# Linear attention: the running sums of the decays made once as 32 rows and loaded per head, in place of four products a head

## Chip, core and metric

The kernel runs on one core of a Trainium2 chip. The metric is the device time of one execution in microseconds (us).

## The reference

Two layers over 512 tokens of width 1024. The first is a gated linear attention with 8 heads of width 128, the second a dilated attention; each is followed by a mixture of experts (32 experts, two per token) and a per-layer embedding. The change lies in the first layer. What matters of it:

```
g = jnp.cumsum(g, axis=-1)
decay = jnp.exp(jnp.where(causal, g[..., :, None] - g[..., None, :], -jnp.inf))
kk = jnp.einsum('bhnid,bhnjd->bhnij', k, k)
a = jnp.where(strict, beta[..., :, None] * kk * decay, 0.0) + jnp.eye(DN_CHUNK)
...
attn = jnp.einsum('bhnid,bhnjd->bhnij', q, k) * decay
q_g = q * jnp.exp(g)[..., None]
```

So each head needs its running sums G of the log decays twice: with tokens down the partitions (a column) and along the free axis (a row, the same on all partitions), to form the differences G_i - G_j, and the row again for exp(G).

## The kernel before

The 512 tokens are four tiles of 128 (`NT`), and the kernel uses chunks of 128 tokens. The layer is the function `delta` (from line 695). Each engine has its own program, in order, and waits on semaphores. The programs run through:

- **gates** (`gates_sums` L552, `gates_scalar` L560, `gates_vector_sums` L624): the log decays `glog` of all 8 heads (128 tokens x 4 tiles x 8 heads), their running sums by one product with the triangle `upto`, and exponentials of these. TensorE puts these small products between the projections of the first head.
- **`keys(h)` for each head.** TensorE (L810): eight projections of the next head's queries, sums of squares of this head (L70, L71), the four decay products (L823), eight projections of the next head's keys, then the products of keys with keys (L831), keys with queries (L833) and a transposition (L836). VectorE (L997): the convolutions of the next head (L970, L973), the difference (L1009), its clips at 0 from both sides (L1012, L1013), the copy of the next head's decays (`decays`, L995), the scaling of queries and keys (L1017, L1019), which the products wait for, and the products with decays and gates (L1024 to L1033). ScalarE (L1156): logarithms and exponentials, among them exp of the row (`eGrow`, L1168).
- **The inverses.** SyncE exports 32x32 blocks of L of each head to DRAM (`export`, L1236). When four heads are exported they are gathered into one tile (L1247), GpSimd inverts them (`invert_blocks`, L673), SyncE stores the blocks in DRAM (`scatter`, L1249) and loads them back per head (`inverse`, L1260). The store of the first four heads stands in SyncE's program ahead of the export of head 6; behind that come the first half of the output weights (L1272) and the inverses of heads 0 and 1 (L1267).
- **`recur(h)` for each head** (TensorE L845): joins the blocks of the inverse (L857 is the first use of a loaded inverse), and runs the recurrence over the four tiles, with the projections of later heads' values and gates in between.

SyncE's program is one list (from L1279): loads, 16 stores of zeros into the DRAM tensor of the inverses, then a loop over heads of export and weights, then what is above. GpSimd's program (L1211) is some small sums, two memsets of the tile `Tb`, and the two inversions.

The decay products are these, with `glogB` the head's decays copied over 128 columns:

```
for t in range(NT):
    last = pe.matmul(tile(bank[5], t), k.glogB[:, t, :], k.upto, start=True, stop=True)
last.then_inc(s.grow, 1)
```

After the layer come the experts, with weights streamed from DRAM through a ring of slots, and then the second layer.

Of the kernel before, what the change touches and what calls it, by code (L numbers as in the profile page):

```python
# [15 lines left out]
F32 = mybir.dt.float32  # L16
# [7 lines left out]
P = 128  # L24
D = 1024
SEQ = 512
NT = SEQ // P
# [374 lines left out]
def gate_semaphores(k):  # L402
    g = norm_semaphores(k, "dg")
    (g.ident, g.gain, g.diag, g.spread, g.raw, g.row, g.divided, g.first_half) = (
        k.sem(f"dg_{name}") for name in ("ident", "gain", "diag", "spread", "raw", "row", "divided", "first_half"))
    odd_semaphore(k, g, "dg")
    g.x = [(k.sem(f"dg_x{t}"), 16) for t in range(NT)]
    (g.early, g.late, g.cb, g.ab, g.eb, g.shifted, g.es, g.ln, g.eA, g.glog, g.sums, g.eG, g.diff, g.steps,
     g.acts, g.consts, g.parts, g.cleared, g.part_even, g.part_odd, g.folds) = (
        k.sem(f"dg_{name}") for name in  # L410
        ("early", "late", "cb", "ab", "eb", "shifted", "es", "ln", "eA", "glog", "sums", "eG", "diff", "steps",
         "acts", "consts", "parts", "cleared", "part_even", "part_odd", "folds"))
    return g
# [138 lines left out]
def gates_sums(pe, k, g):  # L552

    pe.wait_ge(g.glog, 1)
    glog = k.glog[:, :, :].rearrange("p t h -> p (t h)")
    pe.matmul(k.bank[3][:, 0:NT * HEADS], k.upto, glog, start=True, stop=True)
    pe.matmul(k.bank[3][:, NT * HEADS:2 * NT * HEADS], k.ones, glog, start=True, stop=True).then_inc(g.sums, 1)


def gates_scalar(act, k, g):  # L560
# [18 lines left out]
    act.wait_ge(g.sums, 1)  # L579
    act.activation(k.eG[:, :, :].rearrange("p t h -> p (t h)"), k.bank[3][:, 0:NT * HEADS],  # L580
# [74 lines left out]
def delta_semaphores(k):  # L655
    s = Net()
    (s.proj_qk, s.proj_vz, s.conv, s.conv_v, s.cstep, s.sil, s.sil_v, s.sil_z, s.sq, s.ssq, s.grow, s.gB,
     s.clip, s.ln, s.rn, s.qkn, s.grams, s.turned, s.dec, s.eg, s.kt, s.L, s.A, s.qg, s.vstep, s.zeroed,
     s.exported, s.blocks, s.init, s.inv, s.flipped, s.returned, s.tok, s.v_turned, s.X, s.Xs, s.Y, s.Vs,
     s.Z, s.Ts, s.kS, s.r, s.u, s.us, s.dS, s.St, s.o, s.osq, s.oss, s.ln_o, s.rn_o, s.og_step, s.og, s.low, s.olow, s.w_late) = (  # L660
         k.sem(f"dn_{name}") for name in
            ("proj_qk", "proj_vz", "conv", "conv_v", "cstep", "sil", "sil_v", "sil_z", "sq", "ssq", "grow",
             "gB", "clip", "ln", "rn", "qkn", "grams", "turned", "dec", "eg", "kt", "L", "A", "qg", "vstep",
             "zeroed", "exported", "blocks", "init", "inv", "flipped", "returned", "tok", "v_turned",
             "X", "Xs", "Y", "Vs", "Z", "Ts", "kS", "r", "u", "us", "dS", "St", "o", "osq", "oss", "ln_o",
             "rn_o", "og_step", "og", "low", "olow", "w_late"))
    s.qk_landed = [k.sem(f"dn_qk_landed{i}") for i in range(2)]
    s.vz_landed = [k.sem(f"dn_vz_landed{i}") for i in range(2)]
    s.inverse = [k.sem(f"dn_inverse{i}") for i in range(2)]
    return s  # L670
# [24 lines left out]
def delta(k, loads, following):  # L695
# [21 lines left out]

    low, high = slice(0, P // 2), slice(P // 2, P)
# [9 lines left out]
    with nc_block(k) as block:  # L728

        @block.tensor  # L730
        def _(pe):
# [78 lines left out]
            def keys(h, rest):  # L810
# [8 lines left out]
                pe.wait_ge(s.gB, h + 1)  # L819
                wait(pe, s.eg, h)  # L820
                wait(pe, s.clip, 2 * h)
                for t in range(NT):
                    last = pe.matmul(tile(bank[5], t), k.glogB[:, t, :], k.upto, start=True, stop=True)  # L823
                last.then_inc(s.grow, 1)
# [137 lines left out]
        def _(dve):  # L962
# [30 lines left out]
            def decays(h):  # L993

                dve.tensor_copy(k.glogB[:, :, :], bcast(head_of(k.glog, h), 2, P)).then_inc(s.gB, 1)  # L995

            def keys(h):  # L997
# [10 lines left out]
                dve.wait_ge(s.grow, h + 1)  # L1008
                dve.tensor_tensor(k.dif[:, :, :], four(bank[5][:, :]), bcast(head_of(k.G, h), 2, P),  # L1009
# [4 lines left out]
                if h + 1 < HEADS:  # L1014
                    decays(h + 1)
# [97 lines left out]
            decays(0)  # L1113
# [14 lines left out]
        def _(act):  # L1128
# [27 lines left out]
            def keys(h):  # L1156
# [11 lines left out]
                act.activation(k.eGrow[:, :], bank[5][:, :], ACT.Exp).then_inc(s.eg, 1)  # L1168
# [41 lines left out]
        @block.gpsimd  # L1210
        def _(pool):  # L1211
            gates_pool(pool, k, g)
            pool.memset(k.Tb[:, :], 0.0).then_inc(s.init, 1)
            pool.wait_ge(s.init, 1)
            pool.memset(k.Tb[:, 0:BLOCK * BLOCK:BLOCK + 1], 1.0).then_inc(s.init, 1)
            for group in range(2):
                invert_blocks(pool, k, s, group)

        @block.sync
        def _(sp):  # L1220
            per = P // BLOCK

            def weights(h, what, between=None):
# [10 lines left out]
                sp.dma_start(dst, src).then_inc(landed[h % 2], 16)  # L1234

# [50 lines left out]
            for h in range(HEADS - 1):  # L1286
                if h == HEADS - 2:
# [1684 lines left out]
def build(nc, t, out):  # L2972
    with ExitStack() as ctx:
# [116 lines left out]
        with phase():  # L3090
# [54 lines left out]
            k.w_out = t["a_w_out"][0].rearrange("(h p) n -> p h n", p=P)  # L3145
            k.L_blocks = nc.dram_tensor("L_blocks", (2, 64, BLOCK * BLOCK), F32, kind="Internal").ap()
# [22 lines left out]
            k.dif, k.glogB = (four(part(at, 1)) for at in (9, 10))  # L3169
# [134 lines left out]
```

## Time and profile before

| | us |
|---|---|
| median of 3 runs | 1705.66 |
| lowest and highest run | 1704.07, 1707.74 |
| the profiled execution, its own time | 1707.62 |
| its span in the trace | 1705.8 |

The profile is of one execution; its durations are to be held against 1707.62. Engines are called PE (TensorE matmul), PEld (its weight load), DVE (VectorE), ACT (ScalarE), POOL (GpSimd) and SP (SyncE). In a timeline each row gives the start and the length in us, the engine, the line, the operation, the tile written and those read, the shapes and how many instructions were merged; idle time just before it and what ended it stand in brackets. A matmul of float32 shows as two records. Matmuls are pipelined, so a merged row is longer than the distance to the next one, and the distance is what counts. Tiles are named by the buffer they lie in, so most of this layer's are `ring`, and `bank` is PSUM.

### The profile page before, as it was taken

What the parts mean: (1) busy time and instruction counts of PE and PEld (TensorE: products, weight loads), DVE (VectorE), ACT (ScalarE), POOL (GpSimd) and SP (SyncE); (2) the same over time, 40 slices, a digit from 0 to 9 for tenths busy, and PEclk for the clock granted to TensorE, in tenths of its full rate; (3) what the DMA queues carried; (4) which work ended last, traced back from release to release, by engine and by line L of the source; (5) the groups of instructions that cost most, each with busy time, mean ns of one, the idle gap of its engine ahead of it and who ended that gap; (6) DMA issues with size and microseconds to landing.
All of it is one profiled execution on the core that took longest, in us unless ns stands there. A gap on an engine that the chain in (4) does not pass through costs nothing.

```text
span 1705.8 us, 20410 instructions
## 1 busy us (share of the span) xinstructions
PE 1667.0 (98%) x7512; PEld 794.5 (47%) x7512; DVE 702.2 (41%) x1562; ACT 450.0 (26%) x686; POOL 135.3 (8%) x190
## 2 busy tenths in 40 slices
PE   8999999999999999998999999999999999999998
PEld 5555555544343434343355564555344343433343
DVE  5778444414333434342333113366244343434241
ACT  5667233312101010010034716653110101101020
POOL 0036610000000000000000101100000000000000
PEclk9999999999999999999999999999999999999999
DMA  9121432397999999999981020049999999999951
GB/s 291 53 78 41 126 87 75 116 371 282 428 426 427 427 426 426 428 428 427 413 319 50 1 81 26 1 198 376 376 427 426 427 426 427 427 427 428 424 205 42
DMA packets 90939, 481.48 MB, mean 282 GB/s; under 512 B 22896, under 2 KB 40048, under 8 KB 64112
## 3 DMA queue, kind: packets, MB, share of 16 engines
q1 hardware_dynamic: 86256, 472.03, 68.4%
q0 software_dynamic: 4608, 8.40, 1.3%
q8 instruction: 53, 0.87, 0.2%
q14 instruction: 22, 0.18, 0.0%
HBM read 476.73 MB, written 12.06 MB: 287 GB/s over the span
## 4 chain that ended last, share of the span: by engine, by line
PE 62%; DMA 10%; SPq 2%; DVE 1%; ACT 1%; issue 0%; POOL 0%; POOLq 0%; DVEq 0%
PE bank L2271 20%; PE bank L2308 11%; DMA ring<-in_w 9%; PE bank L2779 6%; PE bank L2253 6%; PE bank L1586 5%; PE bank L1424 2%; SPq L2569 2%; PE bank L1461 2%; PE bank L2150 1%; PE bank L1596 1%; PE bank L1839 1%; PE bank L373 1%; PE bank L1464 1%; PE bank L2282 1%; DMA xg<-rows,index 1%
## 5 line engine op out<-in xcount | busy, mean ns | idle before, releaser
L2271 PE MATMUL bank<-ring,xT 128*64 128x512 f32 x2040 | 460.2, 597 | 16.4 <-DMA ring<-in_w 15.6
L2202 DVE TENSOR_TENSOR H<-H,bank 128x512 f32<-128x512 f32 x240 | 154.0, 683 | 291.8 <-PE bank L2253 291.8
L2271 PEld LDWEIGHTS bank<-ring,xT 128*64 128x64 f32 x2040 | 139.7, 136 | 279.9 <-issue 259.9
L2308 PE MATMUL bank<-ring,sg 128*64 128x512 f32 x1008 | 223.4, 595 | 1.1 <-DMA ring<-in_w 0.6
L2308 PEld LDWEIGHTS bank<-ring,sg 128*64 128x64 f32 x1008 | 70.4, 137 | 130.5 <-issue 124.5
L778 PE MATMUL bank<-ring,ring 128*128 128x512 f32 x256 | 129.9, 604 | 0.0
L2779 PE MATMUL bank<-ring,ring 128*128 128x512 f32 x256 | 110.5, 592 | 0.0
L2362 ACT ACTIVATE sg<-bank 128x512 f32<-128x512 f32 x32 | 19.1, 597 | 344.3 <-PE bank L2282 344.3
L2253 PE MATMUL bank<-high,Sb 128*128 128x512 f32 x240 | 106.8, 445 | 0.0
L2192 DVE SCALAR_TENSOR_TENSOR low<-bank,weight_now,high 128x512 fp32r<-128x512 f32 x60 | 45.1, 751 | 135.5 <-ACT high L2373 132.4
L741 PE MATMUL bank<-ring,ring 128*128 128x512 f32 x224 | 98.4, 592 | 0.0
L2373 ACT ACTIVATE high<-bank,weight_now 128x512 fp32r<-128x512 f32 x60 | 41.2, 687 | 212.4 <-PE bank L2308 212.2
L2253 PE MATMUL bank<-low,Sb 128*128 128x512 f32 x240 | 95.2, 397 | 0.0
L2136 POOL DMA_INDIRECT xg<-rows,index x32 | 31.9, 997 | 781.7 <-DVE index L2119 711.2
L1586 PE MATMUL bank<-ring,ring 128*128 128x512 f32 x192 | 85.8, 593 | 0.0
L2253 PEld LDWEIGHTS bank<-high,Sb 128*128 128x128 f32 x240 | 45.3, 189 | 78.9 <-issue 73.0
L2360 ACT ACTIVATE sg<-bank,slot_rstd 128x512 f32<-128x512 f32 x32 | 22.0, 688 | 223.8 <-PE bank L2271 223.8
L2779 PEld LDWEIGHTS bank<-ring,ring 128*128 128x128 f32 x256 | 48.3, 190 | 59.3 <-issue 59.3
L2165 DVE TENSOR_TENSOR sg<-sg,bank 128x512 f32<-128x512 f32 x32 | 22.0, 687 | 108.5 <-PE bank L2271 108.5
L741 PEld LDWEIGHTS bank<-ring,ring 128*128 128x128 f32 x224 | 41.6, 190 | 47.4 <-issue 47.4
L1586 PEld LDWEIGHTS bank<-ring,ring 128*128 128x128 f32 x192 | 35.3, 190 | 37.2 <-issue 36.8
L973 DVE SCALAR_TENSOR_TENSOR ring<-bank,conv_w,ring 128x511 f32<-128x511 f32 (+2 forms) x69 | 51.6, 748 | 2.2
(364 smaller groups left out, 1970.5 us busy)
## 6 DMA issues: line engine op xcount, KB each, us to landing
ring<-in_w SPq DMA_DIRECT2D x172, 2048.0 KB, 27.6
ring<-in_w SPq DMA_DIRECT2D x18, 1024.0 KB, 41.1
ring<-in_w_heads SPq DMA_DIRECT2D x15, 1024.0 KB, 7.3
ring<-in_w SPq DMA_DIRECT2D x26, 512.0 KB, 7.9
ring<-in_w_ple_gate SPq DMA_DIRECT2D x4, 2048.0 KB, 25.3
ring<-in_w SPq DMA_DIRECT2D x4, 1536.0 KB, 8.6
ring<-in_w_kv SPq DMA_DIRECT2D x3, 2048.0 KB, 19.9
ring<-in_b_w_q SPq DMA_DIRECT2D x3, 2048.0 KB, 19.3
```

Source lines behind the costliest of these rows:

```text
L741: m = pe.matmul(bank[j][:, :], w[:, c, j, :], k.xnT[:, c, :], start=(c == 0), stop=(c == DC - 1))
L778: m = pe.matmul(bank[j][:, :], w[:, c, j, :], k.xnT[:, c, :], start=(c == 0), stop=(c == DC - 1))
L973: ins = dve.scalar_tensor_tensor(out[:, n:], x[:, 0:SEQ - n], tap(CONV - 1 - n), out[:, n:], ALU.mult, ALU.add)
L1424: last = pe.matmul(bank[(j + 2) % 4][:, tokens], w[:, c, :], k.xnT[:, c, tokens], start=(c == 0), stop=(c == DC - 1))
L1586: last = pe.matmul(bank_of(n)[:, :], w[:, c, :], k.xhT[:, c, :], start=(c == 0), stop=(c == DC - 1))
L2192: dve.scalar_tensor_tensor(low, k.bank[2 + n][:, :], k.weight_now[:, 0:1], high, ALU.mult, ALU.subtract).then_inc(s.low, 1)
L2202: dve.tensor_tensor(out, out, k.bank[6 + j % 2][:, :], ALU.add).then_inc(s.added, 1)
L2253: last = pe.matmul(k.bank[6 + j % 2][:, :], k.Sb[:, t * P:(t + 1) * P], part, start=(m == 0), stop=(m == 1))
L2271: last = pe.matmul(out[e * SLOTS:(e + 1) * SLOTS, :], k.xT[:, at, e * SLOTS:(e + 1) * SLOTS], rows, start=(at == 0), stop=(at == DC - 1))
L2308: last = pe.matmul(k.bank[2 + n][e * SLOTS:(e + 1) * SLOTS, :], k.hT[:, c, e * SLOTS:(e + 1) * SLOTS], w[:, e, :], start=(c == 0), stop=(c ...
L2373: act.activation(parts_of(k, n)[0], k.bank[2 + n][:, :], ACT.Copy, scale=k.weight_now[:, 0:1]).then_inc(s.high, 1)
L2779: last = pe.matmul(k.bank[j % 2][:, :], k.xnT[:, c, t * P:(t + 1) * P], w[:, c, :], start=(c == 0), stop=(c == DC - 1))
```

## The change

The running sums of all heads are made once more as rows: one product of `glog` (as 32 columns, four tiles by eight heads) with the triangle gives 32 rows of 128. ScalarE copies them to SBUF, GpSimd stores them in a DRAM tensor `G_rows` as 8 heads x 512, waits for that, and loads the row of head 0, repeated over the 128 partitions, into `k.row`. For heads 1 to 7 SyncE loads the row when ScalarE has made the exponential of the head before. VectorE's difference and ScalarE's exponential read `k.row` in SBUF in place of bank 5. The copies `decays` and the four products a head go. `k.row` has the place that `glogB` had.

```diff
 def gates_sums(pe, k, g):
-    pe.matmul(k.bank[3][:, NT * HEADS:2 * NT * HEADS], k.ones, glog, start=True, stop=True).then_inc(g.sums, 1)
+    pe.matmul(k.bank[3][:, NT * HEADS:2 * NT * HEADS], k.ones, glog, start=True, stop=True)
+    pe.matmul(k.bank[4][0:NT * HEADS, 0:P], glog, k.upto, start=True, stop=True).then_inc(g.sums, 1)
 def gates_scalar(act, k, g):
     act.wait_ge(g.sums, 1)
+    act.activation(k.row_parts, k.bank[4][0:NT * HEADS, 0:P], ACT.Copy).then_inc(g.rows, 1)
 def delta(k, loads, following):
+    row_of = lambda h: k.G_rows[h:h + 1, :, :].to_broadcast([P, NT, P])
...
         # TensorE, keys(h)
-                pe.wait_ge(s.gB, h + 1)
-                wait(pe, s.eg, h)
-                wait(pe, s.clip, 2 * h)
-                for t in range(NT):
-                    last = pe.matmul(tile(bank[5], t), k.glogB[:, t, :], k.upto, start=True, stop=True)
-                last.then_inc(s.grow, 1)
...
         # VectorE
-            def decays(h):
-
-                dve.tensor_copy(k.glogB[:, :, :], bcast(head_of(k.glog, h), 2, P)).then_inc(s.gB, 1)
...
-                dve.wait_ge(s.grow, h + 1)
-                dve.tensor_tensor(k.dif[:, :, :], four(bank[5][:, :]), bcast(head_of(k.G, h), 2, P),
+                dve.wait_ge(*((s.row, 16 * h) if h else (s.first_row, 16)))
+                dve.tensor_tensor(k.dif[:, :, :], k.row[:, :, :], bcast(head_of(k.G, h), 2, P),
                                   ALU.subtract).then_inc(s.vstep, 1)
...
-                if h + 1 < HEADS:
-                    decays(h + 1)
...
-            decays(0)
...
         # ScalarE, keys(h)
-                act.activation(k.eGrow[:, :], bank[5][:, :], ACT.Exp).then_inc(s.eg, 1)
+                act.activation(four(k.eGrow[:, :]), k.row[:, :, :], ACT.Exp).then_inc(s.eg, 1)
...
         # GpSimd
             gates_pool(pool, k, g)
+            pool.wait_ge(g.rows, 1)
+            pool.dma_start(k.G_rows.rearrange("h t n -> t h n"), k.row_parts).then_inc(s.stored, 16)
+            pool.wait_ge(s.stored, 16)
+            pool.dma_start(k.row[:, :, :], row_of(0)).then_inc(s.first_row, 16)
             pool.memset(k.Tb[:, :], 0.0).then_inc(s.init, 1)
...
         # SyncE
+            def row(h):
+
+                sp.wait_ge(s.eg, h)
+                sp.dma_start(k.row[:, :, :], row_of(h)).then_inc(s.row, 16)
...
             for h in range(HEADS - 1):
+                row(h + 1)
                 if h == HEADS - 2:
...
+            k.row_parts = k.vz[0:NT * HEADS, 1, 1, 0:P]
+            k.G_rows = nc.dram_tensor("G_rows", (HEADS, NT, P), F32, kind="Internal").ap()
...
-            k.dif, k.glogB = (four(part(at, 1)) for at in (9, 10))
+            k.dif, k.row = (four(part(at, 1)) for at in (9, 10))
```

## Rows read from the trace of the kernel before

**Rows 1.** Timeline of PE, the decay products of two heads in turn.

```profile
74.44 1.05 PE L823 MATMUL bank<-triangles,ring 128*128 128x128 f32 x8
75.33 7.03 PE L741 MATMUL bank<-ring,ring 128*128 128x512 f32 x16
...
92.22 1.05 PE L823 MATMUL bank<-triangles,ring 128*128 128x128 f32 x8
```

**Rows 2.** Waits of PE up to 400 us: total us, times, longest us.

```profile
PE bank L876 <- DVE ring L1076: 0.4, 1, 0.4
PE bank L70 <- DVE sq_low L76: 0.2, 1, 0.2
```

**Rows 3.** Timeline of all engines, head 3.

```profile
94.59 0.68 DVE L1009 TENSOR_TENSOR ring<-bank,G 128x512 f32<-128x512 f32 x1
...
95.98 0.42 DVE L995 COPY ring<-glog 128x512 f32<-128x512 f32 x1
...
96.82 0.58 ACT L1168 ACTIVATE rnorm<-bank 128x512 f32<-128x512 f32 x1
...
96.92 0.68 DVE L1019 TENSOR_TENSOR ring<-ring,rnorm 128x512 f32<-128x512 f32 x1
...
100.25 0.75 DVE L970 TENSOR_SCALAR ring<-bank,conv_w 128x512 f32<-128x512 f32 x1 [2.66 <-PE bank L741]
```

**Rows 4.** Timeline of SyncE's queue, from the export of head 3 on.

```profile
104.70 1.73 SPq L1242 DMA_DIRECT2D L_blocks<-ring  x4
...
158.71 2.19 SPq L1258 DMA_DIRECT2D inverses<-Tb  x4
...
167.85 0.51 SPq L1267 DMA_DIRECT2D ring<-inverses  x1
```

**Rows 5.** Timeline of POOL: first and last step of each inversion.

```profile
113.10 0.52 POOL L685 TENSOR_TENSOR ring<-Lb,Tb 64x31 f32<-64x31 f32 x1 [106.33 <-DMA Lb<-L_blocks]
...
156.23 2.00 POOL L692 COPY Lb<-Tb 64x1024 f32<-64x1024 f32 x1
182.91 0.25 POOL L685 TENSOR_TENSOR ring<-Lb,Tb 64x31 f32<-64x31 f32 x1 [24.68 <-DMA Lb<-L_blocks]
...
220.88 1.94 POOL L692 COPY Lb<-Tb 64x1024 f32<-64x1024 f32 x1
```

**Rows 6.** DMA issues at 167.85 us: KB, us to landing.

```profile
ring<-inverses SPq DMA_DIRECT2D x1, 256.0 KB, 9.1
```

**Rows 7.** Timeline of PE, first use of a loaded inverse.

```profile
177.58 0.44 PE L857 MATMUL bank<-ring,ring 32*32 32x32 f32 x16
```

**Rows 8.** Timelines of DVE in head 5 and of POOL in both inversions.

```profile
130.15 0.68 DVE L1009 TENSOR_TENSOR ring<-bank,G 128x512 f32<-128x512 f32 x1
...
133.16 1.16 DVE L1017 SCALAR_TENSOR_TENSOR ring<-ring,rnorm 128x512 f32<-128x512 f32 x1
...
134.90 1.06 POOL L689 TENSOR_TENSOR Tb<-Tb,ring 64x256 f32<-64x256 f32 x1
...
201.86 0.73 POOL L689 TENSOR_TENSOR Tb<-Tb,ring 64x256 f32<-64x256 f32 x1
```

**Rows 9.** Timeline of all engines, gates and head 0.

```profile
29.50 0.20 ACT L580 ACTIVATE eG<-bank 128x32 f32<-128x32 f32 x1
...
41.26 0.68 DVE L1009 TENSOR_TENSOR ring<-bank,G 128x512 f32<-128x512 f32 x1
...
43.59 0.69 DVE L1019 TENSOR_TENSOR ring<-ring,rnorm 128x512 f32<-128x512 f32 x1
...
46.65 1.05 PE L831 MATMUL bank<-ring 128*128 128x128 f32 x8
```

**Rows 10.** The line whose transfers GpSimd issues: ns min/median/max, then landing.

```profile
L2136 POOL DMA_INDIRECT xg<-rows,index x32: 988/988/1196, 407.9 to 1578.9; - x32
...
DMA to landing us min/median/max: 4.2/10.5/11.8
```

**Rows 11.** Busy time by stretch: five engines, then granted clock, DMA share, GB/s.

```profile
36.00:37.00 1.00, 1.00 (x3) 0.39 (x3) 0.69 (x1) 1.00 (x3) 0.00 (x0) 1.00 1.24 269
```

**Rows 12.** The same view, a stretch with a stall of PE.

```profile
404.00:414.00 10.00, 8.76 (x48) 4.34 (x48) 6.59 (x28) 4.20 (x8) 1.20 (x1) 1.00 0.19 65
```

More of the change, by code:

```diff
@@ L408, in gate_semaphores @@
     (g.early, g.late, g.cb, g.ab, g.eb, g.shifted, g.es, g.ln, g.eA, g.glog, g.sums, g.eG, g.diff, g.steps,
-     g.acts, g.consts, g.parts, g.cleared, g.part_even, g.part_odd, g.folds) = (
+     g.acts, g.consts, g.parts, g.cleared, g.part_even, g.part_odd, g.folds, g.rows) = (
         k.sem(f"dg_{name}") for name in
         ("early", "late", "cb", "ab", "eb", "shifted", "es", "ln", "eA", "glog", "sums", "eG", "diff", "steps",
-         "acts", "consts", "parts", "cleared", "part_even", "part_odd", "folds"))
+         "acts", "consts", "parts", "cleared", "part_even", "part_odd", "folds", "rows"))
     return g
@@ L656, in delta_semaphores @@
     s = Net()
-    (s.proj_qk, s.proj_vz, s.conv, s.conv_v, s.cstep, s.sil, s.sil_v, s.sil_z, s.sq, s.ssq, s.grow, s.gB,
+    (s.proj_qk, s.proj_vz, s.conv, s.conv_v, s.cstep, s.sil, s.sil_v, s.sil_z, s.sq, s.ssq,
      s.clip, s.ln, s.rn, s.qkn, s.grams, s.turned, s.dec, s.eg, s.kt, s.L, s.A, s.qg, s.vstep, s.zeroed,
      s.exported, s.blocks, s.init, s.inv, s.flipped, s.returned, s.tok, s.v_turned, s.X, s.Xs, s.Y, s.Vs,
-     s.Z, s.Ts, s.kS, s.r, s.u, s.us, s.dS, s.St, s.o, s.osq, s.oss, s.ln_o, s.rn_o, s.og_step, s.og, s.low, s.olow, s.w_late) = (
+     s.Z, s.Ts, s.kS, s.r, s.u, s.us, s.dS, s.St, s.o, s.osq, s.oss, s.ln_o, s.rn_o, s.og_step, s.og, s.low, s.olow, s.w_late,
+     s.stored, s.row, s.first_row) = (
          k.sem(f"dn_{name}") for name in
-            ("proj_qk", "proj_vz", "conv", "conv_v", "cstep", "sil", "sil_v", "sil_z", "sq", "ssq", "grow",
-             "gB", "clip", "ln", "rn", "qkn", "grams", "turned", "dec", "eg", "kt", "L", "A", "qg", "vstep",
+            ("proj_qk", "proj_vz", "conv", "conv_v", "cstep", "sil", "sil_v", "sil_z", "sq", "ssq",
+             "clip", "ln", "rn", "qkn", "grams", "turned", "dec", "eg", "kt", "L", "A", "qg", "vstep",
              "zeroed", "exported", "blocks", "init", "inv", "flipped", "returned", "tok", "v_turned",
              "X", "Xs", "Y", "Vs", "Z", "Ts", "kS", "r", "u", "us", "dS", "St", "o", "osq", "oss", "ln_o",
-             "rn_o", "og_step", "og", "low", "olow", "w_late"))
+             "rn_o", "og_step", "og", "low", "olow", "w_late", "stored", "row", "first_row"))
     s.qk_landed = [k.sem(f"dn_qk_landed{i}") for i in range(2)]
```

## Prediction

> **What bounds the kernel now.** I read the stretch that the change touches, the linear-attention layer up to some 380 us, and there first TensorE in order of time. In the loop over heads (`keys`) TensorE starts a head's four decay products at 74.44 and the next head's at 92.22, a period of 17.78 us [rows 1]. Inside it instructions follow each other without a gap: the product group at 74.44 is followed by a projection at 75.33, so the four products take 0.89 us of TensorE's time (the 1.05 us in the row is the length of the pipelined group). The list of what TensorE waited for says the same: behind the first loads, there is 0.4 us and 0.2 us [rows 2]. So in this stage TensorE sets the time, and a product that it needn't make is time saved, as long as nothing else is late next.
>
> Two views show what could be. The first is one head on all engines [rows 3]. VectorE subtracts at 94.59, copies the decays for the next head at 95.98, scales queries and keys, and then idles 2.66 us before 100.25 for the key projection. That is the slack against a TensorE that comes 0.89 us sooner.
>
> The second is the side path by way of DRAM. After head 3 SyncE exports four blocks of L at 104.70, GpSimd inverts four heads from 113.10, SyncE stores the inverses at 158.71, and the second load of the first head's inverse is issued at 167.85 [rows 4, 5] and lands 9.1 us later [rows 6], at 176.95. TensorE uses it at 177.58 [rows 7]. This is the row on which the forecast rests: the path arrives only 0.6 us before it is needed, and its start moves with head 3, not with head 7.
>
> **The change, part by part.**
>
> *Four products a head go.* 8 x 0.89 = 7.1 us of TensorE before `recur(0)`, 4 x 0.89 = 3.56 before head 3's products of keys that the first export needs. *One product is added* in `gates_sums`, between projections: two passes at 0.89/8 = 0.11, so 0.22 us on the path. TensorE would reach its use at 177.58 - 7.1 + 0.2 = 170.7.
>
> *The inverse path* starts 3.56 - 0.22 = 3.3 us sooner, so its load would land at 173.6, and TensorE would wait 2.9 us or more in `recur(0)`. Nothing hides this: TensorE's program is in order, and the projections that it could do meanwhile stand behind the wait. From head 4 to head 7 the saving is thus lost again.
>
> *The subtraction changes its operand* from PSUM to SBUF, so both its inputs are in SBUF, while GpSimd works. GpSimd took 156.23 + 2.00 - 113.10 = 45.1 us for the first four heads, beside a busy VectorE, and 220.88 + 1.94 - 182.91 = 39.9 us for the same instructions later [rows 5]. Beside GpSimd the subtraction with its PSUM operand stays at 0.68 us, where the instruction at 133.16, with two SBUF operands, takes 1.16 instead of 0.68; GpSimd's own step of 256 elements at 134.90 takes 1.06, and 0.73 in the second group [rows 3, 8]. So a subtraction from SBUF costs GpSimd some 0.33. It meets GpSimd in heads 5 and 6 only (head 4's, one period after 94.59, is at 112.37, ahead of 113.10): 0.66. Also VectorE's work in head 6 comes 7 x 0.89 - 0.22 = 6.0 us sooner and GpSimd 3.3, so one to three more of such instructions fall on GpSimd's end: 0.33 to 1.0. The copies that go give back something. I take 1.0 in all; ends are 0 (the copies give all back) and 1.7. The load then lands, and TensorE resumes, at 174.6.
>
> The Trainium skill (SBUF — State Buffer, Who interferes with whom) holds that of two such instructions the later one is blocked for the whole of the other. By that each meeting would cost the 0.68 of the other instruction; the trace doesn't agree, the row has 0.33.
>
> *The first row.* GpSimd waits for the copy of the new product by ScalarE, stores 16 KB, waits for that, loads 256 KB. The copy takes the place of the activation at 29.50 [rows 9] and, like it, 0.20; with the product ahead of it it ends near 29.95. The only transfers that GpSimd issues now are the indirect loads, 4.2 us to landing at the least, 10.5 at the median [rows 10]. Two of them: 38.4 at the least, 51.0 by the medians. The subtraction can start at 41.5 (41.26 plus the product), and could be late by 1.9 us: 46.65 - 0.89 + 0.22 = 46.0 is when TensorE wants the scaled keys, and from the subtraction to those are 43.59 + 0.69 - 41.26 = 3.0 us, 2.6 without the copy [rows 9]. So up to 43.4 it costs nothing. The medians are of 512 KB under a full stream of weights; here the DMA engines are full too (share 1.24 at 36 us [rows 11]), but with 16 KB and 256 KB I take 5 us each, 40 us, nearest to the low end. No cost, ends 0 and 7.6. The Trainium skill (DMA: Bandwidth & Descriptors, Anatomy of one DMA — SWDGE (gpsimd) path) gives 2.0 us plus bytes at 436 GB/s; by that, as an estimate, the row lands at 34.6, and the cases below in which it is late fall away.
>
> *Edits at nothing, and their cover.* The seven other row loads are issued by SyncE once the decay exponential of the head before is done, 96.82 + 0.58 = 97.4 [rows 3]; behind that wait stands the export, which waits until 104.70 anyway [rows 4], and the load is needed at 112.37, 15 us later, where the slowest of these loads shown took 9.1 [rows 6]. GpSimd's clearing of its tile stands behind the two new waits, but is wanted at 113.10 only. ScalarE's copy pushes its exponentials by 0.4, covered by the projections on TensorE; without that cover 0.4, once. The decay copy that goes (0.42) is VectorE's, off the path. The exponential that reads SBUF has 2 us of room.
>
> *Sum.* TensorE resumes at 174.6 in place of 177.58: 3.0 us saved, ends 177.58 - 173.6 = 4.0 and, with 1.7, 2.3. All that follows, weight stream included, is started by events behind `recur(0)` and moves along. A stall of 4 us brings no slower clock: in 404 to 414, where TensorE is busy 8.76 of 10 us, the granted clock is 1.00, which is 2.4 GHz [rows 12]. The profiled execution took 1707.6 (span 1705.8 and 1.8 around it): 1704.6. The median of the runs lies 2.0 lower: **1702.7 us**.
>
> **The rivals.** *Full gain.* The inverse isn't waited for, and 7.1 - 0.2 = 6.9 us stay: 1698.8. It needs the 18.7 us from GpSimd's end (158.23) to the landing (176.95) to shrink by 4; the 9.1 us of the load stand behind a large load that was queued ahead of it, which is for it, but nothing in the change moves that. 10%.
>
> *GpSimd blocked for whole instructions.* Two subtractions and two of the others in head 6 hold it for 0.68 each [rows 8]: 2.7 in place of 1.0, TensorE resumes at 176.3, 1.3 us are saved, 1704.4. For it: 5.2 us more in the first inversion than in the second; against it: the 0.33. 11%. It is what the rule of the Trainium skill named above (SBUF — State Buffer) would make of these meetings.
>
> *First row somewhat late*, landing between 43.4 and 46.4: each us late is a us lost, since head 3 and the inverses move with head 0. A landing at 45 leaves 1.4 us, 1704.3. 10%.
>
> *Slower by the first row.* One mechanism: store and load on GpSimd's queue at the pace of the medians. From a landing at 46.4 the 3.0 us are gone; at 51.0 it is 7.6 - 3.0 = 4.6 us slower, 1710.3. For it: full DMA engines until some 40 us; against it: the sizes. 5%.
>
> That the change doesn't do what it says would need the products' time to be filled by another wait in the loop; the idle 2.66 us on VectorE speak against it. It's in the forecast's low end.
>
> **How the numbers follow.** The forecast, 1701.7 to 1703.4 by its ends, has 64%. A measurement of this kernel can tell about 0.2% (3.4 us, 1702.25) from no change. Faster by more: the full gain's 10% and the part of the forecast in which GpSimd loses under 0.6 us, 24%. Slower by more: 5%. The rest, 61%, is within. The range takes in the forecast's ends, the scatter of the runs (1704.07 to 1707.74), the blocked GpSimd and most of the late rows: 1699.5 to 1705.2; it leaves out the full gain and the slower case.
>
> **What would show it.** Right: TensorE's period in `keys` is 16.89; no product group from `glogB`; the wait ahead of the first use in `recur(0)` is 3 to 4.5 us long and put down to the load of the inverses; GpSimd starts at 109.8 and takes 45 to 47 us; the first subtraction starts at 41.5, not at a landing. Wrong: no wait in `recur(0)`; or a first subtraction behind 43.4; or a wait of TensorE for scaled keys in heads 1 to 3; or a time below 1699.5.

## The result, and the profile after

| | us |
|---|---|
| median of 4 runs after | 1714.98 |
| lowest and highest | 1714.55, 1715.16 |
| median of 4 runs of before, on the same chip | 1705.16 |
| ratio, 95% interval | 1.0051, 1.0039 to 1.0063 |
| the profiled execution after, its span | 1714.99, 1713.2 |

The change makes the kernel slower by 9.8 us. The forecast was 1702.7. Between the two profiled executions it is 7.4 us, since that of before was the slowest of its runs. The edit shifts the line numbers: L741 and L778 are L745 and L782 after, L857 is L855, L1009 is L1003, L2308 is L2309.

The stage itself came out close to the forecast. TensorE in order of time (start, length, and in brackets idle time with what ended it):

```profile
71.18 0.80 PE L70 MATMUL bank<-sq_high,ones_r 128*128 128x512 f32 x1
...
72.50 7.03 PE L745 MATMUL bank<-ring,ring 128*128 128x512 f32 x16
...
88.06 0.80 PE L70 MATMUL bank<-sq_high,ones_r 128*128 128x512 f32 x1
...
174.59 0.44 PE L855 MATMUL bank<-ring,ring 32*32 32x32 f32 x16 [4.66 <-DMA ring<-inverses]
174.96 2.04 PE L782 MATMUL bank<-ring,ring 128*128 128x512 f32 x2
176.79 1.06 PE L861 MATMUL bank<-consts,vz 128*128 128x128 f32 x4
177.79 0.64 PE L866 MATMUL bank<-ring 32*32 32x32 f32 x16
```

No decay products stand between the sums of squares and the projection, and the period of a head is 88.06 - 71.18 = 16.88 us in place of 17.78 [rows 1]. The first use of an inverse comes at 174.59 in place of 177.58 [rows 7], behind 4.66 us of waiting for its load. The other engines, and the DMA issues of GpSimd (KB, us to landing):

```profile
33.48 0.61 POOL L1207 DMA_DIRECT2D ring<-G_rows  x1 [3.22 <-DMA G_rows<-vz]
...
41.04 0.68 DVE L1003 TENSOR_TENSOR ring<-ring,G 128x512 f32<-128x512 f32 x1
...
109.73 0.49 POOL L688 TENSOR_TENSOR ring<-Lb,Tb 64x31 f32<-64x31 f32 x1 [74.47 <-DMA Lb<-L_blocks]
...
154.77 2.32 POOL L695 COPY Lb<-Tb 64x1024 f32<-64x1024 f32 x1
```

```profile
ring<-G_rows POOLq DMA_DIRECT2D x1, 256.0 KB, 5.6
G_rows<-vz POOLq DMA_DIRECT2D x1, 16.0 KB, 3.7
```

The first row lands at 33.48 + 5.6 = 39.1, 2 us ahead of the subtraction at 41.04. GpSimd begins the inversion 3.4 us sooner than before [rows 5] and takes 154.77 + 2.32 - 109.73 = 47.4 us.

Two things went otherwise. The first is in the stage, by stretches of 4 us (busy time of PE, PEld, DVE, ACT and POOL, then the granted share of TensorE's clock, the DMA share and GB/s):

```profile
170.00:174.00 4.00, 0.00 (x0) 0.00 (x0) 0.00 (x0) 0.00 (x0) 0.00 (x0) 1.00 1.14 336
174.00:178.00 4.00, 3.41 (x30) 1.93 (x32) 0.67 (x3) 0.00 (x0) 0.00 (x0) 0.63 0.45 94
178.00:182.00 4.00, 4.00 (x34) 2.08 (x30) 2.42 (x6) 0.00 (x0) 1.34 (x5) 0.94 0.84 251
```

TensorE resumed at the lower of its two clock levels (1.2 GHz): the mean in 174 to 178 is 0.63. The first two matmuls at L782 took 2.04 us, where the same pair took 1.12 before. The lead over the kernel before was 177.58 - 174.59 = 3.0 us at L855, 179.45 - 177.79 = 1.7 at L866 and 1.1 from head 2 to the layer's end (390.89 before, 389.79 after at L373).

The second is far behind the edit, and larger. What TensorE waited for in the whole span (us, times, longest):

```profile
PE bank L2272 <- DMA ring<-in_w: 13.8, 21, 1.2
PE bank L2309 <- issue: 7.3, 2, 5.6
PE bank L490 <- DMA consts<-in_consts: 4.8, 1, 4.8
PE bank L855 <- DMA ring<-inverses: 4.7, 1, 4.7
```

L2309 waits twice for "issue", that is for nothing that the profile shows; before, it had no such entry. In the timeline after it is the last expert's down-projection (`expert_down_last`), once in each layer:

```profile
844.45 0.39 PE L2254 MATMUL bank<-low,Sb 128*128 128x512 f32 x1
850.40 9.00 PE L2309 MATMUL bank<-ring,sg 128*64 128x512 f32 x32 [5.55 <-issue]
859.41 0.47 PE L2240 MATMUL bank<-high,Sb 128*128 128x512 f32 x1
...
1632.37 3.19 PE L2309 MATMUL bank<-ring,sg 128*64 128x512 f32 x13 [0.33 <-DMA ring<-in_w]
1637.31 4.51 PE L2309 MATMUL bank<-ring,sg 128*64 128x512 f32 x19 [1.75 <-issue]
```

And the same places before:

```profile
847.55 0.40 PE L2253 MATMUL bank<-low,Sb 128*128 128x512 f32 x1
848.20 7.09 PE L2308 MATMUL bank<-ring,sg 128*64 128x512 f32 x32 [0.26 <-DMA ring<-in_w]
855.31 0.47 PE L2239 MATMUL bank<-high,Sb 128*128 128x512 f32 x1
...
1627.36 7.09 PE L2308 MATMUL bank<-ring,sg 128*64 128x512 f32 x32 [0.32 <-DMA ring<-in_w]
```

At 844.45 the changed kernel is 3.1 us ahead, at L2240 4.1 behind. The layer-0 group costs 5.55 - 0.26 = 5.3 us of idle time and 9.00 - 7.09 = 1.9 of slower matmuls, again at a lower clock (0.79 in 850 to 860, 1.00 before); in layer 1 it is 1.75 us and 3.19 + 4.51 - 7.09 = 0.6, there with the granted clock at 1.00 in 1632 to 1644, so that the 0.6 is not the clock's. Together 9.6 us. The second idle time falls between the 13th and 14th record of one group; the 13th and 14th are the two passes of one product, so no wait of the program can stand there.

What else moves at that moment? The DMA packets in two narrow stretches, of after (847 to 848 us) and of before (834 to 837): packets, MB, share of 16 engines.

```profile
q1 hardware_dynamic: 162, 0.40, 104.1%
q8 instruction: 1, 0.02, 6.6%
```

```profile
q1 hardware_dynamic: 143, 1.25, 99.7%
q8 instruction: 1, 0.02, 2.2%
```

Queue q8 carries code, in packets of 16 KB. After, a packet starts in the middle of TensorE's idle time; before, it comes 13 us ahead of L2308, and the next one at 850 to 852, with L2308 already running. That q8 is TensorE's own code shows in a straight stretch of the kernel before. These windows (columns as above) run from one q8 packet to the next:

```profile
258.00:280.00 22.00, 22.00 (x126) 12.57 (x125) 10.68 (x23) 8.37 (x13) 0.00 (x0) 1.00 0.22 72
280.00:302.00 22.00, 22.00 (x128) 12.64 (x127) 10.39 (x22) 8.36 (x13) 0.00 (x0) 1.00 0.23 72
302.00:324.00 22.00, 22.00 (x128) 12.53 (x126) 10.68 (x23) 8.36 (x13) 0.00 (x0) 1.00 0.30 96
```

Matmuls and weight loads of TensorE together are 251, 255 and 254: one packet per 256 instructions or so. During the later passes of the expert loop (before: 662 to 834) there is none.

So the theory that the experiments had to test, called the **code theory** in what was expected: the change takes 131 instructions off TensorE's program (31 products of two passes, each with a weight load, are 124; 7 waits), half a packet, and all code behind moves by that against the packets' edges. The pages of the profile agree with the 124: 7450 matmuls and as many weight loads after, 7512 of each before. Behind the expert loop TensorE jumps over the loop for further passes (needed only if an expert gets more tokens than fit), over 1.2 packets of code, to `expert_down_last`. Counted from the program, the loop's end and the jump are 0.70 of a packet apart. By this count, before, a packet's edge lies between them; as TensorE passes it the next packet is asked for, the one into which the jump goes. After, the edge lies 0.14 behind the jump in layer 0: nothing has asked for the target. In layer 1 the target is in a packet that is there, but some 30 instructions ahead of its end.

Two traces bear the count out. Before, the packet of 835.2 us comes 92 matmuls and weight loads ahead of the jump. In e8 below, which has the changed kernel's code up to the jump and then runs straight on, it comes at 844.5, 38 of them behind that place. Together that is a shift of 130, where the count has 131. The two idle times also fit one size: from the end of the work ahead of the jump to the work that had to wait it is 5.55 us in layer 0 and 1637.31 - 1632.37 + 0.33 = 5.3 in layer 1, where 13 records and a short wait for weights fill the first part of it. That the fetch starts at the jump is worked out from this, and not seen.

### The profile page after: what moved, and what is told of

Read it like the earlier page. It is cut to its first block, busy times and chain, and to the rows that moved or that the text cites. A ratio compares the mean times of both kernels' runs of the same rounds, so it can differ in the third digit from the quotient of the medians.

```text
span 1713.2 us, 20281 instructions
## 1 busy us (share of the span) xinstructions
PE 1663.9 (97%) x7450; PEld 788.8 (46%) x7450; DVE 699.7 (41%) x1554; ACT 450.3 (26%) x687; POOL 139.0 (8%) x192
## 4 chain that ended last, share of the span: by engine, by line
PE 61%; DMA 11%; SPq 2%; DVE 1%; issue 1%; ACT 1%; POOL 0%; POOLq 0%; DVEq 0%
PE bank L2272 20%; PE bank L2309 11%; DMA ring<-in_w 10%; PE bank L2780 6%; PE bank L2254 6%; PE bank L1587 5%; PE bank L1425 2%; SPq L2570 2%; PE bank L1462 2%; PE bank L2151 1%; PE bank L1597 1%; DMA rows<-H 1%; PE bank L1465 1%; PE bank L2283 1%; PE bank L1840 1%
## 5 line engine op out<-in xcount | busy, mean ns | idle before, releaser
L2272 PE MATMUL bank<-ring,xT 128*64 128x512 f32 x2040 | 460.1, 597 | 14.8 <-DMA ring<-in_w 13.8
L2272 PEld LDWEIGHTS bank<-ring,xT 128*64 128x64 f32 x2040 | 139.8, 137 | 278.2 <-issue 259.3
L2309 PE MATMUL bank<-ring,sg 128*64 128x512 f32 x1008 | 225.9, 600 | 8.1 <-issue 7.3
L2309 PEld LDWEIGHTS bank<-ring,sg 128*64 128x64 f32 x1008 | 71.0, 138 | 139.5 <-issue 133.5
L782 PE MATMUL bank<-ring,ring 128*128 128x512 f32 x256 | 130.9, 609 | 0.0
L2193 DVE SCALAR_TENSOR_TENSOR low<-bank,weight_now,high 128x512 fp32r<-128x512 f32 x60 | 45.1, 751 | 135.5 <-ACT high L2374 132.4
L745 PE MATMUL bank<-ring,ring 128*128 128x512 f32 x224 | 98.4, 592 | 0.0
L745 PEld LDWEIGHTS bank<-ring,ring 128*128 128x128 f32 x224 | 42.1, 190 | 47.9 <-issue 47.3
## 6 DMA issues: line engine op xcount, KB each, us to landing
ring<-in_w SPq DMA_DIRECT2D x18, 1024.0 KB, 39.1
```

The lines of the kernel that those rows point to most:

```text
L745: m = pe.matmul(bank[j][:, :], w[:, c, j, :], k.xnT[:, c, :], start=(c == 0), stop=(c == DC - 1))
L782: m = pe.matmul(bank[j][:, :], w[:, c, j, :], k.xnT[:, c, :], start=(c == 0), stop=(c == DC - 1))
L2193: dve.scalar_tensor_tensor(low, k.bank[2 + n][:, :], k.weight_now[:, 0:1], high, ALU.mult, ALU.subtract).then_inc(s.low, 1)
L2272: last = pe.matmul(out[e * SLOTS:(e + 1) * SLOTS, :], k.xT[:, at, e * SLOTS:(e + 1) * SLOTS], rows, start=(at == 0), stop=(at == DC - 1))
L2309: last = pe.matmul(k.bank[2 + n][e * SLOTS:(e + 1) * SLOTS, :], k.hT[:, c, e * SLOTS:(e + 1) * SLOTS], w[:, e, :], start=(c == 0), stop=(c ...
```

## The experiments

The rivals: the **timing theory** (the end of the experts is merely reached at a worse moment for the weight transfers) and the **DMA theory** (the row loads or the new DRAM tensor disturb later transfers). In what follows, L373 is the first instruction behind the linear-attention layer.

| kernel | L373 reached | idle put down to issue, ahead of or in the last down-projection, layers 0, 1 | median | before, same job | ratio, 95% interval |
|---|---|---|---|---|---|
| before | 390.89 | none, none | 1705.16 | | |
| after | 389.79 | 5.55, 1.75 | 1714.98 | 1705.16 | 1.0051, 1.0039 to 1.0063 |
| e1: 131 waiting instructions | 398.48 | none, none | 1715.13 | 1705.49 | 1.0056, 1.0043 to 1.0069 |
| e2: 40 waiting instructions | 387.94 | 5.57, 5.57 | 1719.43 | 1705.49 | 1.0081, 1.0069 to 1.0093 |
| e3: before with 125 more | 391.80 | 5.46, 1.74 | 1718.14 | 1705.49 | 1.0072, 1.0059 to 1.0085 |
| e4: 131, TensorE busy | 386.77 | none, none | 1703.41 | 1705.49 | 0.9989, 0.9980 to 0.9998 |
| e5: 131, output weights later | 385.95 | none, none | 1702.25 | 1705.56 | 0.9984, 0.9976 to 0.9993 |
| e7: 256, TensorE busy | 388.52 | 5.54, 1.76 | 1716.43 | 1705.56 | 1.0065, 1.0053 to 1.0077 |
| e8: no code to jump over | 385.20 | none, none | 1703.29 | 1704.74 | 0.9994, 0.9985 to 1.0003 |
| e6: output weights later alone | 382.80 | 5.55, 2.00 | 1708.61 | 1704.74 | 1.0022, 1.0012 to 1.0031 |
| e9: output weights later, 131 in the experts | 383.00 | none, none | 1700.75 | 1706.72 | 0.9965, 0.9951 to 0.9978 |
| e10: 131 in the experts alone | 389.52 | none, none | 1704.48 | 1706.72 | 0.9990, 0.9981 to 0.9999 |

The second and third columns are of one profiled execution each, which need not be a typical one: that of e10 took 1708.11, the longest of its 11 runs, that of e8 1700.59, the shortest of 11.

**e1 and e2: instructions put back, as waits.** In `recur(0)`, ahead of the wait for the inverse, on the changed kernel (two waits make one instruction):

```
                     pe.wait_ge(s.A, HEADS)
+                    for _ in range(262):      # e2: 80
+                        pe.wait_ge(s.A, HEADS)
```

Expected of e1: 

> The changed kernel with 131 instructions that only wait (262 waits on a long satisfied semaphore, two to an instruction) on TensorE's queue in recur(0), ahead of its wait for the inverse: as many as the change took off that queue, so that all that follows stands at the same places of TensorE's code as in the kernel before. They run inside the 4.66 us in which TensorE waits at L855 anyway. Code theory (TensorE's code comes in 16-KB packets of queue q8; after the change the piece that holds expert_down_last isn't there when TensorE branches to it over the loop for further experts): the idle 5.55 us ahead of L2309 at 850.40 and the 1.75 us at 1637.31 go, the q8 packet near 847 comes some 12 us earlier, 1702 to 1706 us. Timing theory (the experts' end is reached 1 to 3 us earlier and meets the weight transfers at a worse moment): nothing changes there, 1713.5 to 1716.5. DMA theory (the row loads or the G_rows tensor disturb later transfers): nothing changes either, 1713.5 to 1716.5.

TensorE's timeline in e1:

```profile
183.29 0.64 PE L857 MATMUL bank<-ring,ring 32*32 32x32 f32 x16 [13.52 <-issue]
...
855.38 7.09 PE L2311 MATMUL bank<-ring,sg 128*64 128x512 f32 x32 [0.32 <-DMA ring<-in_w]
```

Both idle times are gone, as the code theory alone has it. The time was missed: the waiting instructions took 13.52 / 131 = 0.10 us each, not the 0.035 that would have fitted into the 4.66 us, so the inverse's first use came at 183.29 and what was won behind was lost ahead.

Expected of e2: 

> The same with 40 such instructions instead of 131. Code theory: by the count of instructions the end of the expert loop of layer 0 still lies ahead of the next packet's edge or crosses it only some ten instructions before the branch, so an idle time of 2 to 5.5 us at the first L2309 of layer 0 stays; in layer 1 the branch's target now falls just behind the edge, so that the 1.75 us after 13 matmuls becomes a wait ahead of the first matmul of L2309, of 2 to 5.5 us. Time 1712 to 1719 us. Timing and DMA theories: as the changed kernel, a wait after 13 matmuls in layer 1, 1713.5 to 1716.5.

```profile
848.16 9.14 PE L2311 MATMUL bank<-ring,sg 128*64 128x512 f32 x32 [5.57 <-issue]
...
1634.62 8.45 PE L2311 MATMUL bank<-ring,sg 128*64 128x512 f32 x32 [5.57 <-issue]
```

The same kind of edit with another number, and the idle time of layer 1 moves from behind the 13th record to ahead of the first and grows from 1.75 to 5.57. Of the three theories only the count against the packets' edges had that. The median lies 0.4 above the range given.

**e3: the kernel before, shifted.** On the kernel before, at the same place:

```
+                    for _ in range(31):
+                        pe.matmul(bank[3][32:64, 0:32], k.ident[0:32, 0:32], k.ident[0:32, 0:32], start=True, stop=True)
+                    for _ in range(2):
+                        pe.wait_ge(s.A, HEADS)
```

Expected: 

> The kernel before with 125 more instructions on TensorE's queue in recur(0) (31 small 32x32 products whose results nobody reads, and one instruction that waits): 125 more are 256 less 131, a whole packet less what the change took off, so the code behind it stands to the packets' edges as in the changed kernel, while all of the old way of making the rows is kept. The products themselves cost about 62 x 0.028 = 1.7 us on TensorE. Code theory: an idle time of 3 to 6 us shows ahead of the first L2308 behind the loop of layer 0 and one of 1 to 3 us inside that of layer 1; 1711 to 1717 us. Timing and DMA theories: no such idle time, 1706 to 1708.5.

```profile
853.67 9.77 PE L2312 MATMUL bank<-ring,sg 128*64 128x512 f32 x32 [5.46 <-issue]
...
1636.85 3.19 PE L2312 MATMUL bank<-ring,sg 128*64 128x512 f32 x13 [0.30 <-DMA ring<-in_w]
1641.78 4.51 PE L2312 MATMUL bank<-ring,sg 128*64 128x512 f32 x19 [1.74 <-issue]
```

This kernel has no row loads and no new tensor, comes to the end of the expert loop at 853.67 - 5.46 = 848.2, as before (848.20 - 0.26 = 847.9), and yet shows both idle times, the second behind the same 13 records. That speaks against both the DMA theory and the timing theory. The median is 1.1 above the range.

**e4 and e7: TensorE busy through the wait.** As e3's edit, on the changed kernel, with 131 instructions in e4 and 256, a whole packet, in e7:

```
+                    for _ in range(2):
+                        pe.matmul(bank[3][:, :], k.upto, k.xnT[:, 0, :], start=True, stop=True)
+                    for _ in range(30):       # e7: 62
+                        pe.matmul(bank[3][32:64, 0:32], k.ident[0:32, 0:32], k.ident[0:32, 0:32], start=True, stop=True)
+                    for _ in range(6):        # e7: none
+                        pe.wait_ge(s.A, HEADS)
```

Expected of e4: 

> The changed kernel with 131 instructions in the same place as in the first, but 32 of them products whose results nobody reads (2 of 128x512, 30 of 32x32) and 3 that wait, so that TensorE works through most of the 4.66 us ahead of L855. Clock theory (of the 3.0 us won by L855 1.9 are lost again because TensorE stands idle from 169.9 to 174.6 and then has a granted clock of 0.63 in 174 to 178): the granted clock stays at 1.00 in 174 to 178, the lead over the kernel before at L866 and at head 1's L855 is 2.5 to 3.0 us instead of 1.66 and 1.43, and the time is 1 to 2 us under that of the first, 1700.5 to 1704.5. Rival (the recurrence's own chain, with the wait for DVE at L874, eats the lead whatever the clock): lead and time as in the first, within 0.5 us.

The stretch behind the wait in e4:

```profile
174.00:178.00 4.00, 4.00 (x33) 2.03 (x33) 2.32 (x6) 0.00 (x0) 0.13 (x1) 1.00 0.57 176
```

Expected of e7: 

> The changed kernel with 64 products whose results nobody reads (2 of 128x512, 62 of 32x32) ahead of the inverse's wait: 256 instructions, a whole packet, so that TensorE's code behind stands to the packets' edges as in the changed kernel, while TensorE is busy through the 4.66 us ahead of L855. Clock theory, and code theory with it: the granted clock stays at 1.00 in 174 to 178 and the lead over the kernel before stays at 2.5 us or more through the stage, but the idle 5.5 us ahead of the first L2309 behind layer 0's loop and the 1.75 us after 13 matmuls in layer 1 are there as in the changed kernel: 1711.5 to 1714.5 us. Rival (it is not the place of the code but TensorE's wait in recur(0) that brings the later idle times): no idle time ahead of L2309, 1701.5 to 1705 us.

The same stretch in e7, and L2313 in its timeline:

```profile
174.00:178.00 4.00, 4.00 (x75) 2.75 (x72) 1.82 (x4) 0.00 (x0) 0.64 (x2) 1.00 0.78 238
```

```profile
850.34 9.59 PE L2313 MATMUL bank<-ring,sg 128*64 128x512 f32 x32 [5.54 <-issue]
```

In both the clock stays at 1.00, so the slower clock in the changed kernel does come of the idle 4.66 us. e7's lead at L373 is 390.89 - 388.52 = 2.4 us, 0.1 under what was expected, where the changed kernel has 1.1. But it has both idle times where the changed kernel has them, and its median is 1.9 above the range, so the 1.3 us more of lead don't show in the time: at the end of the expert loop it is level with the changed kernel (idle until 850.34 and 850.40). e4, with the code back in place, is faster than before. What the clock in the stage is worth in the whole time isn't settled: e4 and e10, with the clock at 1.00 and at 0.61 behind the wait, stand at 0.9989 and 0.9990 of before, but e10 has 2.1 us of added work elsewhere (below).

**e8: no jump.** TensorE's code for the further passes left out, nothing put back:

```
-        more_experts(pe, k, m, r, layer, lambda n, i, pair: more_tensor(pe, k, s, m, n, i, pair),
...
```

Expected: 

> The changed kernel, nothing added, without TensorE's code for further passes over the experts (the loop that stands between the expert loop and expert_down_last and that TensorE jumps over, since with this input no expert has more tokens than fit; left out on TensorE alone, so the kernel would be wrong for other inputs). TensorE's code now runs on from the expert loop into expert_down_last with no jump. Code theory (the jump over more than a packet of code lands in a packet that nothing has asked for): no idle time ahead of L2309's successor behind either layer's loop and no 1.75 us inside it, although no instruction was put back; the lead of 1 to 3 us over the kernel before at the end of layer 0's loop is kept; 1702 to 1706 us. Timing theory (the moment meets the weight transfers badly): the idle times stay, 1713.5 to 1716.5 us.

```profile
840.73 7.09 PE L2309 MATMUL bank<-ring,sg 128*64 128x512 f32 x32 [0.29 <-DMA ring<-in_w]
...
1620.31 7.09 PE L2309 MATMUL bank<-ring,sg 128*64 128x512 f32 x32 [0.34 <-DMA ring<-in_w]
```

A second, different edit takes both idle times away: it is the jump past what has been asked for, not the count of instructions as such.

The trace of e8 shows something else besides. Its code in the stage is that of the changed kernel, yet the first inverse is used 3.0 us sooner, TensorE waits 2.04 us in place of 4.66, and the granted clock stays at 1.00 in 174 to 182:

```profile
171.61 0.44 PE L855 MATMUL bank<-ring,ring 32*32 32x32 f32 x16 [2.04 <-DMA ring<-inverses]
```

The edit lies far behind the stage, so the early L373 of e8 (385.20) belongs to this execution and not to the edit.

A fetch that is in time may have a price too. The kernels that fetch a packet while TensorE is still at the last pair of experts (before, e1, e4, e5, e9, e10) wait there 0.8 to 1.3 us for weights a few us later, 1.28 before; the others don't. Whether the packet causes that was not tried.

**e5 and e6: the output weights behind the inverses.** On SyncE, in e6 alone, in e5 with 131 instructions as in e4 (32 of the small products, no large one):

```
-            w_out_first()
             inverse(0)
             inverse(1)
+            w_out_first()
```

Expected of e5: 

> The changed kernel with 131 instructions added on TensorE's queue ahead of the inverse's wait (32 products of 32x32 whose results nobody reads, some 1.8 us, and 3 that wait), and with SP's queue reordered: the output weights' load (w_out_first) is issued behind the loads of inverse(0) and inverse(1) instead of ahead of them. Theory that those weights hold the inverse up on the DMA queue (2 MB ahead of it, landing about 10 us behind its issue): the first use of the inverse comes at 169.5 to 172.5 instead of 173 to 174.6, what is left of the wait is filled by the added products, the granted clock stays at 1.00 in 170 to 182, no idle time stands ahead of L2309, and the time is 1699 to 1703 us. Rival (the landing is set by the inverse's own loads): first use at 173 to 174.6 as before, and 1702 to 1704.5 us.

Expected of e6: 

> The changed kernel with SP's reorder alone (w_out_first issued behind inverse(0) and inverse(1)), nothing added on TensorE's queue. Theory that the output weights hold up the inverse: the first use of the inverse (L855) comes at 168.5 to 172 instead of 173 to 174.6, TensorE stands idle there for under 2.5 us and the granted clock falls less or not at all, so that the first matmul of the next layer's input (L373) is reached at 384.5 to 387 instead of 389.8. Code theory: TensorE's code stands as in the changed kernel, so the idle 5.5 us ahead of L2309 behind layer 0's loop and the 1.75 us in layer 1 stay, and the time is 1709 to 1713.5 us. Rival (the later idle times come from TensorE's long wait in recur(0)): they go with it, 1700 to 1704 us.

e6's timeline:

```profile
169.38 0.44 PE L855 MATMUL bank<-ring,ring 32*32 32x32 f32 x16
...
843.27 9.82 PE L2309 MATMUL bank<-ring,sg 128*64 128x512 f32 x32 [5.55 <-issue]
```

There is no wait for the inverse left: the 2 MB of output weights ahead of it on the queue had held it up by at least 4 us. (From the end of GpSimd's inversion to the first use it is at most 12.8 us here, 17.1 to 17.5 in after, e8 and e10, where TensorE waits.) L373 comes at 382.80, 8.1 us ahead of before and 1.7 below the range expected. Both idle times stay, which speaks once more against a cause in `recur(0)`; the median is 0.4 below the range. In e5 the first use comes at 171.16, right behind the added products, and both idle times are gone.

**e9 and e10: the code put right outside of the stage.** The 131 instructions behind the first pair of experts of layer 0, in e9 with e6's reorder, in e10 without:

```
         pair(0, q, first=(q == 0), second=(q == 1))
+        if layer == 0 and q == 0:
+            for _ in range(32):
+                pe.matmul(k.bank[7][32:64, 0:32], k.ident[0:32, 0:32], k.ident[0:32, 0:32], start=True, stop=True)
+            for _ in range(6):
+                pe.wait_ge(s.h3, 1)
```

Expected of e9: 

> The changed kernel with SP's reorder (w_out_first behind inverse(0) and inverse(1)) and with 131 instructions put back on TensorE's queue outside the linear attention: behind the first pair of experts of layer 0, where the weight transfers set the pace (32 products of 32x32 whose results nobody reads, some 1.8 us, and 3 that wait). Code theory and the theory of the late output weights together: the stage as in the run with the reorder alone (first use of the inverse near 169 to 172, L373 at 384 to 387), no idle time ahead of L2309 in either layer, and the time 1698 to 1702.5 us, below both kernels. If the added products are not hidden in the experts, up to 1.8 us more. Rival (the weight transfers of the experts take back any lead): 1702.5 to 1705.5 us in spite of the earlier L373.

Expected of e10: 

> The changed kernel with the same 131 instructions behind the first pair of experts of layer 0, and SP's order as the change left it: only the place of TensorE's code is put right, the long wait ahead of L855 and what it costs in granted clock stay. Code theory: granted clock near 0.6 in the 4 us behind the wait as in the changed kernel, L373 at 387 to 390, no idle time ahead of L2309 in either layer; 1701.5 to 1705.5 us, that is within some 3 us under the kernel before. Rival (the idle clock matters later too): 1705.5 us or more.

e9's timeline:

```profile
169.76 0.44 PE L855 MATMUL bank<-ring,ring 32*32 32x32 f32 x16
...
841.06 7.09 PE L2309 MATMUL bank<-ring,sg 128*64 128x512 f32 x32 [0.33 <-DMA ring<-in_w]
```

e10's stretch behind the wait, and its timeline:

```profile
174.00:178.00 4.00, 3.77 (x39) 2.25 (x40) 1.22 (x4) 0.00 (x0) 0.00 (x0) 0.61 0.53 100
```

```profile
174.23 0.44 PE L855 MATMUL bank<-ring,ring 32*32 32x32 f32 x16 [4.45 <-DMA ring<-inverses]
...
847.79 7.09 PE L2309 MATMUL bank<-ring,sg 128*64 128x512 f32 x32 [0.27 <-DMA ring<-in_w]
```

e10 is the change as it was meant, with the 131 instructions put back: the same wait and the same slow clock in the stage, no idle time behind it, 2.2 us below the kernel before, by an interval that just leaves out no change. The added products are not hidden where they stand: in both runs the 64 records take 2.1 us of TensorE, which stands in the way of the next pair (L2272 comes at 438.60 in e10, 436.58 after, though e10 was 0.3 us ahead at L373). e9 is the version that beats both, 6.0 us below before in the same job, with these 2.1 us in it; its L373 is 1.0 below the range expected.

## Why the prediction was wrong

The step that failed is the last of the sum: "All that follows, weight stream included, is started by events behind `recur(0)` and moves along." What follows did not only move in time; its code moved against the packets in which it is fetched, and that cost 9.6 us in two places. e1, e2, e3, e8 and e10 show it from five sides. The prediction follows events and semaphores; where TensorE's next instructions come from is a term that it put at nothing without a reason. The row that could have warned was there: before, the code packet that holds the jump's target is asked for only 13 us ahead of its use.

A second, smaller step failed: "A stall of 4 us brings no slower clock". It rested on a stretch in which TensorE was busy 8.76 of 10 us [rows 12], with stalls in pieces. One idle stretch of 4.66 us is something else: a mean of 0.63 in the 4 us behind it, and 1.9 of the 3.0 us won were gone by head 2. The 4.45 us of e10 were followed by 0.61, the 2.04 of e8 by 1.00. In e4, with the clock at 1.00, the lead of 177.58 - 173.43 = 4.2 us at the first use of the inverse is still 4.1 at L373. What this is worth in the whole time stays open.

The other steps, by their measurement:

- *Products, period:* 16.88 us a head, forecast 16.89. The added product let the subtraction start at 41.04, forecast 41.5.
- *First row:* landed at 39.1, forecast 40, and cost nothing. The estimate from the Trainium skill (DMA: Bandwidth & Descriptors, Anatomy of one DMA) was 34.6; store and load took 3.7 and 5.6 us, so the measurement decides against it, to no effect here. The prediction set its 5 us each below GpSimd's indirect loads because it took these as 512 KB; the trace has 8.40 MB for 32 of them (queue q0), 0.26 each, so size was no reason.
- *Inverse path:* GpSimd began at 109.73, forecast 109.8, and took 47.4 us, forecast 46.1 with ends of 45.1 and 46.8, so 0.6 outside. In the ten runs with the rows it was 47.2 to 47.4 in three (after, e6, e10) and 45.9 to 46.1 in seven; why there are two sizes was not tried. The subtraction itself grew to 0.82 and 0.86 in heads 5 and 6, beside GpSimd. The prediction's estimate of 2.7 us more, by the rule of whole instructions from the Trainium skill (SBUF — State Buffer, Who interferes with whom), is too much for the seven (0.8 to 1.0 more than before) and near in the three (2.1 to 2.3).
- *TensorE's resumption:* 174.59, forecast 174.6. That they agree is in part luck: GpSimd ended 1.2 us later than forecast (157.1, by 109.8 + 46.1 it would be 155.9), and from there to the first use it took 17.5 us in place of 18.7. In e8, with the same code in the stage, it was 171.61, outside the forecast's ends. The wait was 4.66 us, forecast 3 to 4.5, since TensorE was there at 169.9 in place of 170.7.
- *The net:* with the code in place e10 measures 2.2 us less than before in its own job (ratio 0.9981 to 0.9999) and e8 1.5 (0.9985 to 1.0003), where 3.0 were forecast. With e10's 2.1 us of added products taken off it could be 4.3 (an estimate, if none of it is lost later), so the runs place the gain of the stage at some 1.5 to 4.3 us and no closer.

Of the rivals, the full gain was ruled out because "nothing in the change moves" the load ahead of the inverse. That holds: it took another edit, e6, to move it. The slower side was put at 5% and tied to the first row; the mechanism that made the kernel slower was on no list.

## What to carry to other kernels

An edit that takes instructions out of a long unrolled program also shifts all code behind it, and a jump far ahead can then land in code that hasn't been fetched. Look in the profile for idle time put down to "issue", hold the times of the code queue's packets against it, and test by adding the removed number of instructions back, at a place where their cost can be read from the trace, before the edit itself is judged. And where a wait takes the place of work that was removed on TensorE, read the granted clock behind it: part of what was won can go there.

## What the hardware showed that was not expected

- TensorE's code arrives in 16-KB packets, one per some 255 instructions, and in a straight program they are hidden. A jump of 1.2 packets into code that nothing had asked for cost 5.46 to 5.57 us of idle time in after, e2, e3, e6 and e7, of which the packet itself took 1.06 us of a DMA engine (6.6% of 16 engines in 1 us); landing some 30 instructions ahead of a packet's end cost 1.74 to 2.00 us. The Trainium skill (Runtime: NRT & Kernel Launch, Instruction fetch mechanics) says that a taken branch to a target outside of what is held forces a fetch before execution goes on, and that blocks are 16 KB or 256 instructions; the trace agrees with both. Why the fetch takes 5.5 us was not tried; the weight transfers hold the DMA engines at a share of 1.01 at that time.
- The expert loop, 5.7 packets of code by the count, was fetched once: before, six packets come from 546 to 662 us, and none from there to 834.
- An instruction that only waits, for something long done, took 0.10 us on TensorE (13.52 us for 131); 57 records of 32x32 products took 173.43 - 171.63 = 1.80 us in e4, 0.032 each.
